# A two-block network on one core: waits at the ends of the attentions are split, and rotations, differences and squares change places

**Profile.** How to read it: one execution, slowest core, us unless ns; L and a number is a source line. 1 busy time by engine, 2 the same in 40 slices (tenths; PEclk the granted TensorE clock), 3 DMA queues, 4 the chain that set the end, 5 groups by cost and what they waited for, 6 DMA issues and landing times.

```text
span 3175.1 us, 39259 instructions
## 1 busy us (share of the span) xinstructions
PE 3096.2 (98%) x15590; PEld 2122.0 (67%) x15590; DVE 1470.9 (46%) x2853; ACT 685.4 (22%) x1409; POOL 354.1 (11%) x307
## 2 busy tenths in 40 slices
PE   8999999999999999999999999999989999999998
PEld 2445785444433586766866888857768487588887
DVE  2254663211113656636624554445575565355443
ACT  2041221000002417324021000033371321300000
POOL 4400010000000353110000000001231101100000
PEclk9999999999999999999999999999999999999999
DMA  8241247999997121121222222222202112122221
GB/s 336 102 166 41 80 176 285 409 409 408 410 409 287 54 87 54 47 87 40 87 73 73 80 93 87 101 73 74 93 9 93 60 60 100 54 80 93 80 93 40
DMA packets 120150, 435.27 MB, mean 137 GB/s; under 512 B 13344, under 2 KB 15136, under 8 KB 119200
## 3 DMA queue, kind: packets, MB, share of 16 engines
q1 hardware_dynamic: 114768, 417.91, 35.0%
q10 hardware_dynamic: 5200, 14.84, 1.2%
HBM read 428.50 MB, written 4.19 MB: 136 GB/s over the span
## 4 chain that ended last, share of the span: by engine, by line
PE 91%; DVE 4%; ACT 2%; DMA 1%; issue 1%; DVEq 1%; SPq 0%; ACTq 0%
PE bank L737 90%; DMA ring<-in_stream 1%; PE bank L1462 1%; ACT arena L1893 1%; DVE arena L2871 1%; DVEq L2867 0%; ACT arena L1903 0%; ACT arena L1944 0%; PE bank L1457 0%; DVE arena L2869 0%; DVE arena L2899 0%; PE bank L1407 0%; DVE arena L2453 0%; PE bank L1301 0%; DVE arena L2410 0%
## 5 line engine op out<-in xcount | busy, mean ns | idle before, releaser
L737 PE MATMUL bank<-arena 128*128 128x256 f32 (+11 forms) x5632 | 947.8, 368 | 36.0 <-ACT arena L1893 17.2
L737 PEld LDWEIGHTS bank<-arena 128*128 128x128 f32 (+4 forms) x5632 | 653.0, 172 | 282.0 <-issue 145.0
L737 PE MATMUL bank<-arena,ring 128*128 128x256 f32 (+2 forms) x1952 | 514.5, 418 | 3.1 <-DVE y L2332 1.8
L737 PE MATMUL bank<-h,ring 128*128 128x256 f32 (+2 forms) x1776 | 512.1, 445 | 1.6 <-issue 1.3
L737 PEld LDWEIGHTS bank<-arena,ring 128*128 128x128 f32 (+1 forms) x1952 | 345.5, 185 | 152.1 <-issue 107.9
L737 PEld LDWEIGHTS bank<-h,ring 128*128 128x128 f32 (+1 forms) x1776 | 325.6, 187 | 149.3 <-issue 113.0
L2177 POOL TENSOR_TENSOR sq<-sq 128x512 f32<-128x512 f32 (+1 forms) x67 | 88.4, 1319 | 1767.8 <-ACT sq L1676 1767.8
L737 PE MATMUL bank<-ring,arena 128*64 128x512 f32 (+2 forms) x1120 | 258.3, 602 | 14.9 <-ACT arena L1695 12.3
L737 PE MATMUL bank<-y,arena 128*128 128x256 f32 (+1 forms) x1100 | 247.1, 381 | 0.0
L737 PEld LDWEIGHTS bank<-y,arena 128*128 128x128 f32 x1100 | 208.5, 190 | 31.1 <-issue 3.0
L737 PE MATMUL bank<-y,ring 128*128 128x256 f32 (+1 forms) x752 | 216.6, 442 | 0.0
(11 more groups left out here) (341 smaller groups left out, 2834.9 us busy)
## 6 DMA issues: line engine op xcount, KB each, us to landing
ring<-in_stream SPq DMA_DIRECT2D x618, 512.0 KB, 4.8
arena<-in_stream SPq DMA_DIRECT2D x108, 512.0 KB, 13.4
h<-in_stream SPq DMA_DIRECT2D x36, 512.0 KB, 12.0
sig<-in_stream SPq DMA_DIRECT2D x17, 512.0 KB, 12.6
sq<-in_stream SPq DMA_DIRECT2D x17, 512.0 KB, 13.0
x<-in_xT ACTq DMA_DIRECT2D x1, 2048.0 KB, 11.8
arena<-memory_kv ACTq DMA_DIRECT2D x4, 512.0 KB, 6.9
outT<-h ACTq DMA_DIRECT2D x8, 256.0 KB, 2.1
```

The source lines that it names most:

```text
L737: ins = pe.matmul(out, lhsT, rhs, start=start, stop=stop, skip_group_check=loose)
```

**Starting point.**

- time, median of 3 (lowest to highest): 3177.02 us (3176.73 to 3177.19)
- the profiled execution: its time, its span: 3176.86 us, 3175.1 us
- granted clock, mean: 0.996 of full speed
- busy: PE, PE weight load: 3096.2 us (98%), 2122.0 us (67%)
- busy: DVE, ACT, POOL: 1470.9 us (46%), 685.4 us (22%), 354.1 us (11%)
- the chain that ended last: PE 91%, DVE 4%, ACT 2%, DMA 1%, issue 1%, DVEq 1%

**Task.**

```python
for l in range(DEPTH_2):
    h = rmsnorm(x, norm_mix[l])
    (a_q, a_k, a_v, b_q, b_kc, b_vc, b_ks, b_vs, b_kw, b_vw, b_g,
     c_qa, c_kv, c_kr, g_br) = jnp.split(h @ w_in[l], offsets, axis=-1)
    o_a = swa_mixer(a_q, a_k, a_v, positions, swa_sinks[l])
    o_b = nsa_mixer(b_q, b_kc, b_vc, b_ks, b_vs, b_kw, b_vw, b_g, positions, ...)
    o_c = mla_mixer(c_qa, c_kv, c_kr, positions, ...)
    g = jax.nn.sigmoid(g_br.astype(jnp.float32)).reshape(B, S, N_BRANCH, D).astype(x.dtype)
    merged = (g[:, :, 0] * (o_a @ w_br_a[l])
              + g[:, :, 1] * (o_b @ w_br_b[l])
              + g[:, :, 2] * (o_c @ w_br_c[l]))
    x = x + merged @ w_out[l]
    x = x + cross_attn(rmsnorm(x, norm_xattn[l]), rmsnorm(mem, norm_mem[l]),
                       w_xq[l], w_xkv[l], w_xo[l])
    h = rmsnorm(x, norm_ffn[l])
    gate_h, up_h = jnp.split(h @ w_gate_up[l], 2, axis=-1)
    x = x + (jax.nn.silu(gate_h) * up_h) @ w_down[l]
```

**Change tried.**

- Section 1: ACT rotated `b_f2` 0 before the attention and `b_f2` 1 after step 2; now it does them after its steps 1 and 3. PE's wait for the bank of `b_f2` 0 moves from step 2 to step 3.
- Section 3: PE waits for the query tile of each head just before that head's scores in unit 0, where it waited for the last tile before all of them. The first output tile (`xo` 0) is multiplied in two pieces, 384 tokens after the third output copy and 128 after the fourth.
- The latent norms tell after each tile, and the first product after the query norm waits tile by tile.
- The last two of four differences of the input (`fold_input`) move from DVE's work before section 0 into its steps 4 and 6.
- In the first block ACT squares heads 2 and 3 before the gates and roots of both; before, gate, square and root went head by head.

```diff
--- before.py
+++ after.py
@@ -1427,7 +1427,7 @@
                 no = N[0].no
                 ub = l * N_UNITS
 
-                def attend(sec, ready=None, values=None, behind=None):
+                def attend(sec, ready=None, values=None, behind=None, query=None):
 
 
                     us = SECTION[sec]
@@ -1440,7 +1440,9 @@
                                 ready(s)
                             if n >= 2:
                                 pe.wait_ge(exped, n - 1)
-                            for side, cols, q, k, start, stop in u["s"]:
+                            for i, (side, cols, q, k, start, stop) in enumerate(u["s"]):
+                                if s == 0 and query is not None:
+                                    query(i)
                                 ins = mm(bank[:, 2 * (n % 2) + side, cols], q, k, start, stop, loose=True)
                             ins.then_inc(scored, 1)
                         if lag <= s < len(us) + lag:
@@ -1547,7 +1549,7 @@
                     if s in (4, 6):
                         N[0].wait_taken(pe, no("b_f2", s // 2 - 2))
                         pe.wait_ge(pool_made, LATE_TURN[l] + s // 2 - 1)
-                    if s == 2:
+                    if s == 3:
                         N[0].wait_taken(pe, no("b_f2", 0))
 
                 def b_behind(s):
@@ -1579,14 +1581,13 @@
                     ins = mm(bank[group, 0, :], W.tile()[:, 0:32], xh(k), k < 4, k >= 4, loose=True)
                 ins.then_inc(parts_made, 1)
                 W.done()
-                pe.wait_ge(lat_normed, 2 * l + 1)
 
                 def mla_tile(kind, i):
                     n = no(*MLA[kind, i])
                     if kind == "key":
                         gemm(n, lambda k: latent[3 + k], 2)
                     else:
-                        gemm(n, lambda k: latent[k], 3)
+                        gemm(n, lambda k: latent[k], 3, normed=(lat_normed, 5 * l) if (kind, i) == MLA_TILES[0] else None)
 
                 for kind, i in MLA_TILES[0:4]:
                     mla_tile(kind, i)
@@ -1596,7 +1597,7 @@
                 ms_sum(("kv", l))
                 for kind, i in MLA_TILES[4:8]:
                     mla_tile(kind, i)
-                pe.wait_ge(lat_normed, 2 * l + 2)
+                pe.wait_ge(lat_normed, 5 * l + 5)
                 for i in range(2):
                     mla_tile("key", i)
                 value_quads = [W.tile(4) for _ in range(2)]
@@ -1639,10 +1640,16 @@
                     if j == 0:
                         ms_sum(("x", l))
                 pe.wait_ge(loaded_kv, 32 * l + 32)
-                N[0].wait_taken(pe, no("xq", 3))
-                attend(3)
-                pe.wait_ge(o_out, l * 16 + 16)
-                for t in range(8):
+                attend(3, query=lambda i: N[0].wait_taken(pe, no("xq", i)))
+                b = begin(no("xo", 0))
+                ws = [W.tile() for _ in range(4)]
+                for tokens, outs in ((slice(0, 3 * P), 15), (slice(3 * P, T), 16)):
+                    pe.wait_ge(o_out, l * 16 + outs)
+                    for k in range(4):
+                        ins = mm(b[:, tokens], ws[k], OT[:, k, tokens], k == 0, k == 3, loose=True)
+                ins.then_inc(made2, 1)
+                W.done()
+                for t in range(1, 8):
                     gemm(no("xo", t), lambda k: OT[:, k, :], 4)
 
                 gemm(no("gu", 0), lambda k: y[:, k, :], KD, normed=(xg_made, l * 16 + KD))
@@ -1741,17 +1748,32 @@
                         pool_gate(t, rstd[:, t % 2, :])
             pool_gate(6, rstd[:, 0, :])
             N.wait_taken(act, n1("pm6", 1))
-            for hh in range(4):
+
+            def head_gate(hh):
                 N.wait_taken(act, n1(f"g{hh}"))
                 act.activation(gT[:, hh, :], gT[:, hh, :], ACT.Silu).then_inc(g_silu, 1)
+
+            def head_square(hh):
                 act.wait_ge(heads_done, hh + 1)
                 act.activation(osq[:, hh, :], bank[:, hh, :], ACT.Square).then_inc(x_squared, 1)
+
+            def head_root(hh):
                 act.wait_ge(x_summed, 2 * KD + hh + 1)
                 if hh >= 2:
                     act.wait_ge(o_made, hh - 1)
                 act.activation(rstd[:, hh % 2, :], bank[:, MS_BANK, :], ACT.Ln, bias=c_("eps"), scale=1.0 / DV)
                 act.drain()
                 act.activation(rstd[:, hh % 2, :], rstd[:, hh % 2, :], ACT.Exp, scale=-0.5).then_inc(rstd_o, 1)
+            for hh in range(2):
+                head_gate(hh)
+                head_square(hh)
+                head_root(hh)
+            head_square(2)
+            head_square(3)
+            head_gate(2)
+            head_gate(3)
+            head_root(2)
+            head_root(3)
             pool_gate(7, sig[:, 1, :])
 
             def gates(N, name, count, func, first, between=None):
@@ -1982,8 +2004,7 @@
                 act.drain().then_inc(cmp_silu, 1)
                 for j in range(2):
                     rotated("b_f1", j, range(4))
-                rotated("b_f2", 0, range(4))
-                attend(1, lambda s: rotated("b_f2", 1, range(4)) if s == 2 else None)
+                attend(1, lambda s: rotated("b_f2", s // 2, range(4)) if s in (1, 3) else None)
                 merge_gates(2 + 3 * l)
 
                 def latent_ready(k):
@@ -2919,14 +2940,19 @@
                         norm(lambda k: x[:, k, :], lambda k: h[:, k, :], lambda k: mix_gain[:, k:k + 1], 0, KD, inc=h_made)
                     turned_tile("a_fm", j, Q[:, j, :] if j < 4 else K[:, 0, :], cosR, sinR, HD ** -0.5 if j < 4 else 1.0)
                     if j >= 3:
-                        for step in (2 * j - 6, 2 * j - 5):
-                            ins = fold_input(step, xfold)
-                            if step == 3:
-                                ins.then_inc(xfold_made, 1)
+                        fold_input(j - 3, xfold)
                 def v_taken(m):
                     take(N, no("v", m), vtok[:, 3 - m, :], width=408)
                 v_taken(0)
-                attend(0, lambda s: v_taken(s // 4 + 1) if s in (3, 7, 11) else None)
+
+                def attention_between(s):
+                    if s in (3, 7, 11):
+                        v_taken(s // 4 + 1)
+                    if s == 4:
+                        fold_input(2, xfold)
+                    if s == 6:
+                        fold_input(3, xfold).then_inc(xfold_made, 1)
+                attend(0, attention_between)
                 g0 = l * G_LAYER + 8
                 merge_start(l, 0)
                 merge_pairs(1 + 3 * l)
@@ -2977,8 +3003,7 @@
                 seven("lat0")
                 seven("lat1")
                 wait_root("q")
-                norm(lambda k: latent[k], lambda k: latent[k], lambda k: p2("qn", k), 0, 3)
-                dr().then_inc(lat_normed, 1)
+                norm(lambda k: latent[k], lambda k: latent[k], lambda k: p2("qn", k), 0, 3, inc=lat_normed)
                 take(N, no("lat"), latent[4])
 
                 def mla_take(kind, i):
@@ -3011,8 +3036,7 @@
                 dve.tensor_tensor(K[0:32, 4, :], K[0:32, 4, :], turn2[0:32, :], ALU.add)
                 dr().then_inc(kr_made, 1)
                 wait_root("kv")
-                norm(lambda k: latent[3 + k], lambda k: latent[3 + k], lambda k: p2("kvn", k), 1, 2)
-                dr().then_inc(lat_normed, 1)
+                norm(lambda k: latent[3 + k], lambda k: latent[3 + k], lambda k: p2("kvn", k), 1, 2, inc=lat_normed)
                 for tile in MLA_TILES[4:10]:
                     mla_take(*tile)
```

**Forecast.** PE is busy for 98% of the span, so only its short waits can be won. Late rotations +10.4 us less 7.5 us of gains give +2.9 us, 3179.9 us; predicted 3179.5 us, 8 times in 10 between 3171.5 and 3185.0.

**Outcome.** The kernel needs nearly the same time, 0.24% more.

The changed kernel takes 3184.94 us (median of 10 runs, 3182.79 to 3186.94) against 3177.11 us before (10 runs beside it, 3175.52 to 3179.53): ratio 1.0024, 95% interval 1.0015 to 1.0033, slower by about 7.8 us. The forecast was 3179.5 us in 3171.5 to 3185.0: the way was right, the time lies only 0.06 us inside the upper end of the range, and the outcome held likeliest, within 0.2%, is not the one measured.

A forecast was written before the change was run, and what follows sets the result against it.

The forecast's parts named there:

- the outcome held likeliest: Whole kernel: within 0.2% of the time before, chance 0.62; slower by over 0.2% had 0.21, faster 0.17.
- 7.0 us from the start of a rotation to its turned tile: Section 1: from ACT starting a rotation to POOL ending that tile's turn takes 7.0 us (2303.86 to 2310.89).
- a stand of PE before turning unit 0: Section 1: POOL scales unit 0 only after its first turn, to about 2306.7, so PE stands some 4 us.
- a second rotation held up by the first: Section 1: second rotation starts near 2310.7, its tile comes near 2317.7, where unit 6 wants it at about 2312.5.
- The reckoned delay of 5.2 us per layer: Section 1: late turned tile for unit 6, the won 2.83 us already counted; +10.4 us in all.
- the squares of the last heads: Squares of the heads, made by ACT in the first block: -1.8 us.
- the query tiles: Section 3: idle 0.83 us goes, scores of unit 0 end about 1.4 us sooner; -2.8 us in two layers.
- the split output tile: Section 3, first output tile: -1.3 us.
- the moved differences: Starts of the first attentions wait 2.1 and 0.35 us; about -1.6 us of that goes.
- The forecast of +2.9 us: Whole kernel: 10.4 us lost by the late rotations less 7.5 us won elsewhere, giving 3179.9 us.

**Why the prediction was right in its mechanism and short in its size.**

**The main cause.** The kernel became slower because both rotations of the sparse attention's last query tiles were put later. They stand at the head of a chain of three engines: ACT copies rows, POOL turns the tile from them, PE needs the tile for the scores of units 4 to 7, and POOL scales the first unit only behind its first turn. With the rotations late, PE waited 3.55 us for that scaling and 3.5 to 3.8 us for the second turned tile in each layer, where it had waited 2.83 us once. With the rotations alone put back the changed kernel took 3169.86 us, 15.1 us less; with the rotations alone moved, the kernel before took 3191.56 us, 14.0 us more. Both directions agree.

**That POOL stands behind the rotations: right.** The prediction reckoned 7.0 us from the start of a rotation to its turned tile, and from it a stand of PE before turning unit 0, and a second rotation held up by the first. The trace shows these: 7.0 us again for the second tile (2314.34 to 2321.35), a wait of 3.55 us before the turning where some 4 us were reckoned, and the wait for the second tile. It also shows a third wait, of 0.60 us for the bank of the first tile, that the prediction did not name. The reckoned delay of 5.2 us per layer, 10.4 in all, answers to 5.1 and 4.8 us of added idle time, 9.9 in all.

**What it left out: the clock after the waits.** The section cost 13.9 us, not 10.4. The other 4.0 us come from matrix products made at the lower of PE's two clock levels, 1.2 instead of 2.4 GHz: in the two layers 17.0 us at half clock (granted 0.50 to 0.52) in place of 6.8 us, in stretches that begin in the long waits or soon after them. With 2.8 us of products that no one reads put into the wait before unit 6, that wait's half-clock stretch was absent in both layers, and the products from the scores of unit 6 on took 1.5 us less in the first layer and 1.6 in the second. Of the 20 waits of 2.8 us or more in section 1 of the seven traces one, of 3.14 us, was followed by full clock, so an absence in two of two is strong evidence and not certainty. The medians of that run (3182.09 against 3184.94 us) point the same way, but their intervals overlap, so the evidence is its trace. The Trainium skill, "TensorE: Matmul & The Clock Gate", section "Terms", gives the cost of throttled time as that time times one minus the granted ratio, half of it here. The trace agrees in the second layer: 3.4 us more at half clock, 1.5 us lost. In the first it is 6.8 us more for 2.5 us lost, less than half, and 1.1 us of that stretch fell into a wait, where PE had nothing to multiply.

**The gains: nearly right.** In the profiled pair the squares of the last heads brought 2.1 us (1.8 forecast), the query tiles 1.07 us in each layer (1.4 forecast), the split output tile 0.92 us in each layer (0.65 forecast), the moved differences 0.4 us in each layer (1.6 for both forecast). That is 6.9 us for the 7.5 forecast. The moved differences brought only half of their forecast. In the first layer DVE reached the first maxima over 3 us sooner, but ACT still had squares of the input to make, each behind a sum on POOL, and its exponentials started only 1.5 us sooner, of which 1.1 us was the lead that PE had at that point anyway.

**The sum.** 13.9 - 6.9 = 7.0 us. The profiled pair differs by 8.1 us. The remaining 1.1 us are lost at the first weights (0.5 us), near 985 us (0.6) and near 1474 us (0.4), less 0.2 us each near 480 us and after section 1 of the second layer; they are not explained. The forecast of +2.9 us was short by the clock's 4.0 us, and by about 1 us that is the unexplained part and the small misses of the other terms. That the measured time is still in the stated range, with 0.06 us to spare, is owed to the range's width and not to the sum.

**Open, and what fell.** Before the experiments the first rotation was expected to carry nearly all of the loss. With only the second one late the kernel took 3176.50 us, 6.6 us above the kernel with both put back, so the second accounts for 44% of the loss. The first alone was not run late. Nor is POOL's order the whole of the cause: with the first turn placed behind the scaling of two units the kernel took 3182.81 us, and the wait passed on to the turned tile. What decides whether a wait is followed by 3.4 us, 6.8 us or nothing at half clock stays open.

**What to carry to other kernels.**

A wait that one engine's long task causes is not removed by moving the task behind the next consumer; first follow what stands behind the task on every other engine, in its program's order, and when each of those is wanted. Price an added wait of PE as its idle time plus what the products after it lose at half clock: here 9.9 us of added waiting cost 4.0 us more. Where several small changes go in at once, time the one that touches a chain of three engines by itself: without it, the other four made this kernel 7.7 us faster than before.

**What the runs showed of the hardware.**

- In section 1 of the two layers PE had 20 waits of 2.8 to 5.3 us, in seven traces: 2.8 us before, 3.5 to 3.8 us after, 5.3 us with only the second rotation late. Nineteen were followed by, or ran into, a stretch at half clock of 3.4 or 6.8 us. One was not: 3.14 us, in the first layer of the kernel whose first turn stands behind two scalings. The two waits of 1.5 us that were left by the filling were not either.
- The length of a wait does not decide it alone. A wait of 1.86 us near 474 us was followed by, or ran into, half clock in all seven traces, and one of 1.77 us near 237 us in none.
- The same wait can go either way. The first attention of the first layer starts with a wait of 1.7 us in the changed kernel and in the one with the rotations put back. In the first the clock stayed full. In the second it fell to half for 3.4 us (below), and PE, which had been 2.6 us ahead of the kernel before, came out only 1.5 us ahead. The kernel before and the one with the rotations alone moved both wait 2.09 us at this place; the clock stayed full in the first and fell to half for 3.4 us in the second, which cost 1.6 us. So some of the spread of about 3 to 5 us between runs of one kernel may be this; that was not tested.

```profile
1054.03 0.70 PE L737 MATMUL bank<-arena 64*128 64x256 f32 x4 [1.70 <-ACT arena L1915]
```

```profile
1055.40:1058.80 3.40, 3.40 (x16) 1.73 (x15) 1.76 (x6) 1.11 (x5) 0.72 (x1) 0.50 0.00 0
```
